# One wait a unit: ScalarE writes both halves of the upper weights one behind the other

## The edit

Each unit had two waits, one before each half: half h of unit u waited until TensorE had finished 2u + h - 3 halves. Now there is one wait, before the first half, for 2u - 2 halves, and the two writes follow each other.

```diff
                 j = d % RING
                 act.wait_ge(raw_in[j], i * 16 + 16 * ((u0 + d) // RING + 1))
+
+                lead = i * 8 + (2 * (u0 + d) - 2)
+                if not (isinstance(i, int) and lead <= 0):
+                    act.wait_ge(pe_half, lead)
                 for h in range(2):
-                    lead = i * 8 + (2 * (u0 + d) + h - 3)
-                    if not (isinstance(i, int) and lead <= 0):
-                        act.wait_ge(pe_half, lead)
                     act.activation(whi[:, (2 * j + h) % 4, :, :], raw[:, j, h * HALF:(h + 1) * HALF, :],
                                    ACT.Copy).then_inc(hi_ready, 1)
```

## The computation

```
proj = h @ w_in                      # first block, 2048 x 6656
m @ w_mem_kv;  x + mixed @ w_out
proj = h @ w_in_2                    # second block
merged = (sigmoid(g_a) * (from_heads(o_a) @ w_branch_a)
          + sigmoid(g_b) * (from_heads(o_b) @ w_branch_b))
merged @ w_out_2
# experts: top 16 of 16384 for each of 8 heads, computed densely with gates
q = ht @ w_query
act = gelu(expert_u @ x);  out = (gates * act) @ expert_v
```

## Where the time went without the edit

| | |
|---|---|
| time, median of 3 (range) | 3045.18 us (3036.18 to 3081.54) |
| profiled execution, its time | 3046.44 us |
| profiled execution, its span | 3044.4 us |
| granted TensorE clock, mean | 0.976 |
| TensorE busy, matmuls (weight loads) | 2920.0 us, 96% (2865.2 us) |
| GpSimd busy | 2303.5 us, 76% |
| ScalarE busy | 1319.1 us, 43% |
| VectorE busy | 1060.5 us, 35% |
| writes of `whi` (L413) | 920, mean 1057 ns |
| writes of `wlo` (L390) | 920, mean 2520 ns |

### Profiler output for the unedited kernel

The page is one execution under the profiler, slowest core; times in us unless marked ns, Lnnn a source line. Parts: engine busy times, 40 slices in busy tenths (PEclk is TensorE's granted clock), DMA queues, the critical chain, the costliest instruction groups (busy, mean ns, idle before and its releaser), DMA issues.

```text
span 3044.4 us, 59481 instructions
## 1 busy us (share of the span) xinstructions
PE 2920.0 (96%) x24374; PEld 2865.2 (94%) x24374; DVE 1060.5 (35%) x1542; ACT 1319.1 (43%) x1546; POOL 2303.5 (76%) x925
## 2 busy tenths in 40 slices
PE   8999989999999997999999888999999999999998
PEld 7999979899999995999999887999999999999998
DVE  4103355424100004323399998040404012043321
ACT  5364452554544332444353554344343434444333
POOL 5777640379888870778789746899998989999995
PEclk9999989999999996999999999999999999999999
DMA  5444420145555540445445454656564565656653
GB/s 225 175 160 164 155 94 0 70 166 184 179 176 195 189 166 1 152 167 194 178 160 195 170 194 172 219 189 223 188 226 178 210 216 188 226 186 225 224 193 110
DMA packets 85676, 523.94 MB, mean 172 GB/s; under 512 B 8657, under 2 KB 23121, under 8 KB 24402
## 3 DMA queue, kind: packets, MB, share of 16 engines
q1 hardware_dynamic: 68258, 489.12, 45.2%
q10 hardware_dynamic: 17328, 33.56, 3.0%
HBM read 503.77 MB, written 18.87 MB: 172 GB/s over the span
## 4 chain that ended last, share of the span: by engine, by line
PE 51%; POOL 27%; issue 18%; DVE 2%; ACT 2%; POOLq 0%; DVEq 0%; ACTq 0%
PE banks L1253 50%; POOL wlo L390 27%; PE banks L1358 0%; ACT whi L413 0%; DVE xlo L778 0%; POOLq L389 0%; DVE T L771 0%; DVE qt L960 0%; POOLq L384 0%; ACT vb L597 0%; ACT kd L593 0%; DVE dec L938 0%; DVE ycv L894 0%; ACT L477 0%; ACT za L674 0%
## 5 line engine op out<-in xcount | busy, mean ns | idle before, releaser
L390 POOL TENSOR_TENSOR wlo<-raw,whi 128x1024 fp32r<-128x1024 f32 x920 | 2298.8, 2520 | 688.1 <-ACT whi L413 686.1
L413 ACT ACTIVATE whi<-raw 128x1024 fp32r<-128x1024 f32 x920 | 948.7, 1057 | 750.5 <-PE banks L1253 743.2
L1253 PE MATMUL banks<-xhi,whi 128*128 128x256 f32 x4928 | 674.8, 280 | 16.2 <-ACT xhi L488 6.9
L1253 PE MATMUL banks<-xhi,wlo 128*128 128x256 f32 x4928 | 671.7, 279 | 7.4 <-POOL wlo L390 6.9
L1253 PE MATMUL banks<-xlo,whi 128*128 128x256 f32 x4928 | 670.4, 279 | 2.0 <-DVE xlo L778 2.0
L1253 PEld LDWEIGHTS banks<-xhi,whi 128*128 128x128 f32 x4928 | 616.2, 190 | 19.6 <-issue 12.0
L1253 PEld LDWEIGHTS banks<-xhi,wlo 128*128 128x128 f32 x4928 | 615.1, 189 | 10.1 <-POOL wlo L390 10.0
L1253 PEld LDWEIGHTS banks<-xlo,whi 128*128 128x128 f32 x4928 | 614.6, 189 | 2.6 <-DVE xlo L778 2.6
L822 DVE TENSOR_TENSOR X<-banks,X 128x256 f32 (+1 forms) x128 | 54.3, 424 | 805.4 <-PE banks L1253 805.4
L1253 PE MATMUL banks<-hid_lower,whi 128*128 128x256 f32 x2048 | 274.9, 277 | 0.0
L1253 PEld LDWEIGHTS banks<-hid_lower,whi 128*128 128x128 f32 x2048 | 252.2, 188 | 0.0
(11 more groups left out here) (338 smaller groups left out, 2230.9 us busy)
## 6 DMA issues: line engine op xcount, KB each, us to landing
raw<-in_w_exp SPq DMA_DIRECT2D x256, 1024.0 KB, 4.8
raw<-in_w_in SPq DMA_DIRECT2D x132, 1024.0 KB, 4.9
raw<-in_w_out SPq DMA_DIRECT2D x32, 1024.0 KB, 4.9
raw<-in_w_br SPq DMA_DIRECT2D x16, 1024.0 KB, 4.9
raw<-in_w_q SPq DMA_DIRECT2D x16, 1024.0 KB, 4.9
gates<-gst ACTq DMA_DIRECT2D x16, 1024.0 KB, 4.7
gch<-gates ACTq DMA_DIRECT2D x7, 2048.0 KB, 12.8
raw<-in_w_kv SPq DMA_DIRECT2D x8, 1024.0 KB, 9.6
```

What stands on the lines that cost most here:

```text
L390: pool.tensor_tensor(wlo[:, s, :, :], raw[:, j, h * HALF:(h + 1) * HALF, :], whi[:, s, :, :].bitcast(F32), ALU.subtract).then_inc(lo_ready, 1)
L413: act.activation(whi[:, (2 * j + h) % 4, :, :], raw[:, j, h * HALF:(h + 1) * HALF, :], ACT.Copy).then_inc(hi_ready, 1)
L1253: return nc.tensor.matmul(o, lhsT, rhs, start=start, stop=stop, **k)
```

## Forecast, written ahead of the run

The prediction took TensorE to bound the kernel, busy 2920.0 of 3044.4 us, with GpSimd paced by it. Its terms summed to 0 us, give or take 2 us, giving 3045 us, between 3034 and 3062.

## Timing with the edit

New time over old: 1.003, so close to no change.

| | before | after |
|---|---|---|
| median | 3045.68 us (3036.18 to 3089.23, 16 runs) | 3054.32 us (3044.86 to 3060.34, 16 runs) |
| profiled execution, its time | 3046.44 us | 3046.99 us |
| profiled execution, its span | 3044.4 us | 3045.2 us |
| granted TensorE clock, mean | 0.976 | 0.977 |
| TensorE busy | 2920.0 us | 2912.6 us |

The ratio is 1.003 with a 95% interval of 1.0018 to 1.0041: the change costs 8.6 us here, little but clear of the noise. Three of the 16 executions before took 3081.54 to 3089.23 us and are left out of the ratio and its interval; over all 16 the means are 3052.3 us before and 3053.1 us after. The profiled execution after is one of its quickest, so its span shows only 0.8 us of the loss; the places of the loss are to be read stretch by stretch.

What follows compares the result with a forecast made beforehand.

Steps and rivals of the forecast that it cites:

- nothing of this reaches the end: Lower halves for TensorE: slack falls from 6.4 us to 3.7 and 4.1 us, still enough, so 0 us lost.
- does nothing: Expert up units that ScalarE also evicts: both halves already written in one piece, 2.00 us; TensorE stays at 5.44 us.
- The rival: Where VectorE is busy, two 4.49 us lower halves land just late; 1 us in some 70 units, about 3115 us; chance 0.03.

## Afterwards

### Why the prediction was right or wrong

**The time lay in the range, but the forecast of no change did not hold.** The forecast was 3045 us, between 3034 and 3062, with a sum of 0 us, give or take 2 us, for the change. The kernel took 3054.32 us against 3045.68 us, 8.6 us more (ratio 1.003, interval 1.0018 to 1.0041). That it would stay within 2% was right. The range held because it was taken from the spread of earlier executions; the sum behind it missed.

**The main cause: at the start of expert up 3 to 7 the change takes away a pause of GpSimd into which VectorE's gating fitted; GpSimd and VectorE then hold each other up, GpSimd falls behind, and TensorE loses 1.32 us in each of the five segments, by their lengths in the two traces 6.6 us of the 8.6.** These are segments of 16 units, each behind an expert down; the gating multiplies the hidden units for the next expert down by their gates, rounds and subtracts, in four quarters. Before, GpSimd paused 2.82 us in the middle of it, and VectorE did two operations in 1.23 and 1.22 us. After, GpSimd works on, the two take 3.31 and 3.41 us, and eleven halves of GpSimd take 33.9 in place of 32.2 us. The segments take 88.74 us in place of 87.43. The new wait in the 80 units ahead of these segments alone brought 3051.73 us (ratio 1.0024, interval 1.0009 to 1.0039) and 88.87 us in such a segment. The whole change with VectorE's gating spread over more units had no such wait and 87.04 us. And the kernel before, with all its old waits and only the gating begun one unit later, lost 1.7 us in such a segment (89.13 us in expert up 3 and 4). So it is shown that the loss needs the gating beside GpSimd's work. That the pause by itself makes the difference is shown less well: with the old waits put back where they make it, the pause came back, but both traced executions ran at TensorE's slower pace of 2.83 us a half (see below), at which the segments took 90.45 us, without loss, and 90.79 us in the changed kernel. At 2.72 us a half the return to 87.43 us was not seen. The other 2 us are about 1 us each in the memory projection and at the forget gates, where ScalarE's own work stands behind a pair of writes (at the forget gates it starts 1 us later); with the old waits at both places the one wait shrank and the other went.

**The step that failed: "nothing of this reaches the end", from a slack worked out at 2.4 us for GpSimd's half.** The prediction worked out how long before TensorE wants a lower half GpSimd has it ready: 6.4 us before, 3.7 to 4.1 us after. That is enough in steady expert down, which takes 87.04 us before and after. But it was taken as a time that one or two late halves have to use up, and the loss was put at 0 us. Where VectorE gates, a dozen halves in a row take 2.81 to 3.39 us, 3.13 on average, while TensorE wants one each 2.72 us; each adds some 0.4 us to the lag, at the ninth of them the slack is spent, and the segment ends 1.32 us later than before. A slack has to be set against the sum of a stretch, not against one operation.

**A second step was too quick: in expert up, where ScalarE also evicts, the change "does nothing".** That holds from the second write of such a segment on. The first write there still stands ahead of any eviction; with the old waits its first half began 2.70 us before the segment did, with the new one 0.02 us after its start. Putting the old waits back in expert down alone, without that unit, left the segments at 88.77 to 88.79 us.

**The rival named the right engines and the wrong sum.** It had two lower halves of 4.49 us and 1 us lost in each of some 70 units, 3115 us. The traces have halves of at most 3.39 us in these segments and 1.32 us in five places; the halves of over 4.4 us lie elsewhere. Its reason, GpSimd slowed by VectorE, was the reason; it deserved a term of a few us in the sum.

**GpSimd against VectorE.** The trace shows it in durations and not as idle time: VectorE's product of two inputs takes 1.2 us while GpSimd pauses and 3.4 us beside it, and GpSimd's half goes from 2.39 to as much as 3.39 us. The Trainium skill, on the page "SBUF — State Buffer", section "SBUF: two separate sides", says that GpSimd and VectorE, in an operation with two inputs in SBUF or in a mode that takes two ports, share one pair of ports as an exclusive lock, which whoever comes first keeps for the whole instruction. The trace agrees: the excess of a VectorE operation, 2.1 us, is a little less than one GpSimd half, 2.4 us, and the two engines take turns, a half to each operation. The half that follows a product or a subtraction is 1.0 us longer, the one that follows a rounding 0.46 us, each 0.2 us less than that operation takes alone (1.22, 1.23, 0.69 us).

**The verdict hangs on TensorE's pace.** On a further chip the changed kernel took 3054.42 us and the kernel before 3071.82 us, a ratio of 0.9942 (0.9915 to 0.9969): there the change was quicker. On a third the kernel before took 3079.0 us, and 3054.04 us when the gating alone was begun one unit later, which brings waits into expert up as the change does. TensorE goes at 2.72 or at 2.83 us a half and in these traces keeps to one until a wait, or other matmuls in between, break its stream. In the traced execution of a kernel with the old waits back in expert down 0 to 4 and in the first unit written in expert up 3 to 7 it stayed at 2.83 us through 405 halves, 43 us more; the changed kernel's trace on the same chip left the slow pace at a wait for GpSimd. The times of all runs fit this: of 70 executions of kernels whose traces lose about 1.7 us or more in expert up 3 to 7 against 32 halves at 2.72 us, none took over 3067 us; of 115 of kernels whose traces lose 0.4 us or less, the kernel before among them, 52 did. So the waits that the change adds cost 6.6 us and seem to end the slower pace, which costs up to 43 us. That the kernel before lost its time on those chips in this way is likely, but no trace of it there shows it; and on the third chip a kernel that loses nothing in expert up was quick in five of six executions. What decides which pace follows a wait was not found.

### What to carry to other kernels

Where one engine is nearly as busy as the bound one, add up its durations over the stretch in which a third engine interferes with it, and set that sum against its slack; a steady stretch and a mean hide it. A pause of an engine can be of use to another that contends with it, so look at what runs in an idle gap before closing it. Waits of 0.3 us do not stand out in any list of waits, and a part of them is listed with the weight loads; comparing the same segment's length in two traces finds them at once. Two kernels are to be compared on one chip: the kernel before took 3045, 3072 and 3079 us on different ones.

### What the runs showed of the hardware that was not expected

- TensorE has two paces for the same matmuls of 256 columns at a granted clock of 1.00: 2.72 us (113 ns a matmul) or 2.83 us (118 ns) for a half. It keeps one through hundreds of halves, 405 in one trace, and changes where its stream is broken, by a wait or, at one place, by other matmuls; many a wait leaves the pace as it is. In the traces of the kernel before and of the changed kernel, taken first, 247 halves before and 192 after went at the slower one, 6 us in favour of after, which is most of why their spans differ by only 0.8 us.
- VectorE's rounding of 1024 elements, which has one input, took 0.69 us where it began just before GpSimd's half, and 2.76 us in all the other places shown, where GpSimd was at work.
